# Retention begins in another order, the recurrence's outputs are made in halves, and the samples' tile is the last but one of every pair of column blocks

## The chip, the cores and the metric

The kernel runs on one core of one Trainium2 chip. The metric is the time of one execution in microseconds (us) on the device. Engines are named as in the profile: PE (TensorE, matmul), PEld (its weight loads), DVE (VectorE), ACT (ScalarE), POOL (GpSimd), SP (SyncE). SPq, ACTq and POOLq are DMA issues of those engines.

## What is computed

Two layers of a decoder run for a prompt of 1024 tokens and for 8 sample sequences of 8 tokens each, which share all weights.

```python
# layer 0
q, k, v, gates = split(rms_norm(x) @ w_in_even)      # 1024 -> 4096 columns
mix = concat(stick_breaking_attention(...), hgrn2(...)) * silu(gates)
x = x + mix @ w_out_even
# layer 1: retention, 4 heads, DK = 256, DV = 512, chunks of 128 tokens
q, k, v, g = split(rms_norm(x) @ w_in_odd)           # 1024 -> 6144 columns
def step(S, inp):
    qc, kc, vc = inp
    o_inter = einsum('bhtk,bhkv->bhtv', qc, S) * q_decay
    scores = einsum('bhtk,bhsk->bhts', qc, kc) * intra_decay
    o_intra = einsum('bhts,bhsv->bhtv', scores, vc)
    S_new = chunk_decay * S + einsum('bhsk,bhsv->bhkv', kc * k_decay, vc)
    return S_new, o_inter + o_intra
y = x + (rms_norm(o) * silu(g)) @ w_out_odd
```

Outputs are y of both groups, the new rows of K and V, and the final matrix states of the recurrence (HGRN2) and of retention, for the prompt and for each sample sequence.

## The kernel before

Every engine's program is written out by hand, and semaphores order them. The parts follow each other: the even input projection, stick-breaking attention, the recurrence (`hgrn_now`), the odd block (`project_in_now`, which first makes the even output projection and then projects into q, k, v and g), and retention with its output projection (`retention_out`). Between two parts all engines meet, and none starts the next part before the last one is through.

**Projections.** Weights come in pairs of column blocks of 256 columns. For kinds "norm", "copy" and "silu_tm" (`BY_TOKEN`) a pair is made in nine units, one for each tile of tokens: eight of 128 prompt tokens and a last one with the 64 sample tokens (`NT - 1`). The unit of the samples takes 16 matmuls rather than 24, since the high and the low part of its 64 tokens share one stationary operand; DVE then copies the lower 64 rows (L749) and adds them to the upper ones (L751) before the unit is read. The last segment of the odd block is "silu_tm": ACT takes the silu (L590) and issues two DMAs to `g_tm` (L594). While it runs, SP loads what retention begins with (`Ahead.load`).

**Recurrence.** Four heads are worked in an interleaved order of levels. Next to the levels of later heads the `rest` of an earlier head runs as a generator, one piece after each level (`yield` ends a piece). For each head PE makes outputs of eight chunks (L1982, L1984), in two banks of four chunks (`hg_o`), once DVE has made all eight states (L1864, L1867); ACT squares both banks (L1770).

**Retention.** 32 steps n = 8 * head + chunk. In each step PE makes the output `rt_o` (three matmuls of scores, L2295, four instructions of state, L2389), the update `rt_u` (L2295), the scores and the turned keys two steps ahead (`rt_sckt`, L2303, L2305), turns the mix of the step before (L2316), at chunks 2 and 6 makes the samples' outputs (L2329, L2333), then the update of one sample sequence's state, also in `rt_u` (L2417, from the stacks `k_stack` and `v_stack`), and the output projection of two steps before (24 matmuls at L2357). DVE adds the updates to the state (L2592) and to the sample state (`rt_s`, L2608). The stacks are written by DMAs of eight rows each, three per sequence and kind, issued by ACT (L2485) and POOL (L2257). The beginning has work of its own: scores and turned keys of the samples (L2368, L2373), their keys rounded and split (L2494, L2577), their values rounded and split (L2496, L2580), and the first head's output weights rounded and split (L2479, L2553, L2251). `u[0]` and `u[1]` each carry first the prompt's update and then the sample's; each waits for DVE to have read the other.

## Time and profile before

| | |
|---|---|
| three runs, median (range) | 2096.43 us (2091.32 to 2098.95) |
| the profiled execution's own time, its span | 2092.8 us, 2091.0 us |
| mean granted TensorE clock | 0.945 of full speed |
| busy PE / DVE / ACT / POOL | 1895.7 / 862.2 / 522.1 / 594.2 us |
| odd projection ends, retention's first matmul | 1656 us, 1661.10 us after the start |

"Busy" is the time in which an engine worked, and the rest of the span is idle. The number in square brackets at the end of a row of the trace is the engine's idle time before it, with what ended it. PEclk 1.00 is the full clock, 0.50 half of it.

### The profile page before, as it was taken

Reading aid. Unit: us, or ns where it says so; the run is one execution under the profiler, and the core shown is the slowest. Engines: PE = TensorE matmul, PEld = TensorE weight load, DVE = VectorE, ACT = ScalarE, POOL = GpSimd, SP = SyncE. Lnnn points to the kernel's source line nnn. Section 1 sums busy time; section 2 is a strip of 40 time slices with the busy share of each in tenths; the row PEclk is TensorE's granted clock in tenths of the full one; section 3 lists DMA queues with packets and bytes.
Section 4 is the critical chain, followed back from the end, with each engine's and each line's share of the span. In section 5 each row is a group of like instructions: output and inputs, shape, how many; then the busy total and the mean of one; then the engine's idle time right before and its main releaser. Section 6 shows DMA issues by size and latency. Waiting matters only on the chain. (4 is left out here: it accounts for less than half of the span.)

```text
span 2091.0 us, 31333 instructions
## 1 busy us (share of the span) xinstructions
PE 1895.7 (91%) x11538; PEld 1524.9 (73%) x11538; DVE 862.2 (41%) x1480; ACT 522.1 (25%) x1133; POOL 594.2 (28%) x532
## 2 busy tenths in 40 slices
PE   6999999967787786586999999999999879999998
PEld 5789998944454554475889999888888747777776
DVE  3551000047787445673435443111000055656564
ACT  5210110145565432242430000000111133323231
POOL 3332222025565201513033322222231052212130
PEclk9999999978988998598999999999999889999999
DMA  4233222152233265615433333222224387655643
GB/s 149 90 105 106 93 107 93 45 166 76 71 115 100 87 197 151 193 48 184 156 112 107 90 94 103 89 88 88 89 92 133 99 242 218 208 191 170 204 131 126
DMA packets 210238, 261.57 MB, mean 125 GB/s; under 512 B 24260, under 2 KB 150916, under 8 KB 209860
## 3 DMA queue, kind: packets, MB, share of 16 engines
q1 hardware_dynamic: 154436, 199.53, 30.7%
q10 hardware_dynamic: 53680, 55.14, 8.1%
q0 software_dynamic: 2000, 5.25, 0.8%
q8 instruction: 80, 1.31, 0.3%
q14 instruction: 42, 0.34, 0.1%
HBM read 176.10 MB, written 81.40 MB: 123 GB/s over the span
## 5 line engine op out<-in xcount | busy, mean ns | idle before, releaser
L419 PE MATMUL odd_bank<-odd_w_hi,odd_h_hi 128*128 128x512 f32 x576 | 224.1, 389 | 0.0
L419 PE MATMUL odd_bank<-odd_w_lo,odd_h_hi 128*128 128x512 f32 x576 | 224.1, 389 | 0.0
L419 PE MATMUL odd_bank<-odd_w_hi,odd_h_lo 128*128 128x512 f32 x512 | 199.2, 389 | 0.0
L367 POOL CAST odd_w_hi<-odd_raw 128x1024 fp32r<-128x1024 f32 x48 | 51.4, 1071 | 333.3 <-PE odd_bank L419 309.6
L419 PE MATMUL odd_bank<-odd_h_hi,odd_w_hi 128*128 128x362 f32 (+1 forms) x384 | 126.0, 328 | 1.8 <-POOL odd_w_lo L369 1.8
L419 PE MATMUL odd_bank<-odd_h_lo,odd_w_hi 128*128 128x362 f32 (+1 forms) x384 | 126.1, 328 | 0.0
L419 PE MATMUL even_bank<-even_h_hi,even_w_lo 128*128 128x362 f32 (+1 forms) x384 | 126.0, 328 | 0.0
L419 PE MATMUL even_bank<-even_h_hi,even_w_hi 128*128 128x362 f32 (+1 forms) x384 | 125.9, 328 | 0.0
L419 PE MATMUL even_bank<-even_h_lo,even_w_hi 128*128 128x362 f32 (+1 forms) x384 | 125.8, 328 | 0.0
L419 PE MATMUL odd_bank<-odd_h_hi,odd_w_lo 128*128 128x362 f32 (+1 forms) x384 | 125.0, 326 | 0.0
L419 PEld LDWEIGHTS odd_bank<-odd_w_hi,odd_h_hi 128*128 128x128 f32 x576 | 108.1, 188 | 22.4
L419 PEld LDWEIGHTS odd_bank<-odd_w_lo,odd_h_hi 128*128 128x128 f32 x576 | 108.1, 188 | 22.3
L419 PE MATMUL even_bank<-even_w_hi,even_h_hi 128*128 128x512 f32 x288 | 113.8, 395 | 5.0 <-DVE even_head_n L763 4.4
L369 POOL TENSOR_TENSOR odd_w_lo<-odd_raw,odd_w_hi 128x1024 fp32r<-128x1024 f32 x48 | 115.7, 2411 | 3.9
L419 PE MATMUL even_bank<-even_w_lo,even_h_hi 128*128 128x512 f32 x288 | 113.0, 392 | 0.0
L419 PEld LDWEIGHTS odd_bank<-odd_w_hi,odd_h_lo 128*128 128x128 f32 x512 | 96.1, 188 | 20.0
L1067 POOL CAST ap_k_hi<-first_place 128x512 fp32r<-128x512 f32 (+3 forms) x96 | 48.3, 503 | 198.4 <-DVEq L1208 133.5
L2357 PE MATMUL rt_y<-rt_w_hi,rt_m_hi 128*128 128x512 f32 x256 | 103.3, 403 | 0.0
L419 PE MATMUL even_bank<-even_w_hi,even_h_lo 128*128 128x512 f32 x256 | 100.6, 393 | 0.0
L367 POOL CAST even_w_hi<-even_raw 128x1024 fp32r<-128x1024 f32 x32 | 34.0, 1063 | 232.0 <-PE even_bank L419 193.4
L2357 PE MATMUL rt_y<-rt_w_hi,rt_m_lo 128*128 128x512 f32 x256 | 99.9, 390 | 0.0
L2357 PE MATMUL rt_y<-rt_w_lo,rt_m_hi 128*128 128x512 f32 x256 | 99.8, 390 | 0.0
(331 smaller groups left out, 4112.7 us busy)
## 6 DMA issues: line engine op xcount, KB each, us to landing
odd_raw<-in_w_in_odd SPq DMA_DIRECT2D x48, 512.0 KB, 3.9
even_raw<-in_w_in_even SPq DMA_DIRECT2D x32, 512.0 KB, 3.8
k_page<-in_cache_k SPq DMA_DIRECT2D x64, 256.0 KB, 3.1
v_page<-in_cache_v SPq DMA_DIRECT2D x64, 256.0 KB, 3.1
out_ret_sample<-rt_s SPq DMA_DIRECT2D x32, 512.0 KB, 3.2
ahead_place<-in_state_ret SPq DMA_DIRECT2D x24, 512.0 KB, 5.7
v_tm<-odd_shared ACTq DMA_DIRECT2D x64, 128.0 KB, 2.0
g_tm<-odd_shared ACTq DMA_DIRECT2D x64, 128.0 KB, 2.0
```

Source lines behind the costliest of these rows:

```text
L367: nc.gpsimd.tensor_copy(hi, r).then_inc(w_hi_done, 1)
L369: nc.gpsimd.tensor_tensor(lo, r, hi.bitcast(F32), ALU.subtract).then_inc(w_split, 1)
L419: mm = pe.matmul(out, stationary, moving, start=(j == 0), stop=(j == len(pairs) - 1))
L1067: nc.gpsimd.tensor_copy(k_hi[:, m, lo:NQ], sums[:, i % NX, lo:NQ]).then_inc(carry_hi, 1)
L2357: mm = pe.matmul(yp[half][:], a[:, r, :], b[:, r, cols], start=(r == 0 and j == 0), stop=(r == R - 1 and j == len(ops) - 1))
```

## The change

1. **The samples' tile.** Units 7 and 8 of a pair by tokens change places: the samples are unit 7, and the last unit is prompt tile 7 (`tile_of`).
2. **Recurrence.** PE makes the outputs in two pieces of four chunks, the first one piece of work earlier, and each waits for the states of its own chunks. ACT squares each half in the piece in which it is made.
3. **Loads ahead.** `Ahead.load` no longer loads three sample states (512 KB each). It loads the samples' q, k (256 KB each) and v (512 KB) and the first two of four rows of output weights (512 KB each), the latter into the tile that held raw weights, so it now also waits until those are split. SP loads the sample states and the other two rows of weights after the meeting.
4. **Retention's beginning.** The values of the samples come before their keys on ACT and DVE, step 1 is prepared before the stacks are issued, POOL prepares step 1 first, the first weights are rounded in step 1 rather than 0 and POOL splits its half in step 3 of its own program rather than 1.
5. **Sample states one step later.** The update of the sample state of step m (L2417, L2608) is made in step m + 1, and the last one after the last step. SP's stores and loads of sample states move with it.

```diff
+def tile_of(kind, u):
+    return {NT - 2: NT - 1, NT - 1: NT - 2}.get(u, u) if kind in BY_TOKEN else u
...
     def load(self, sp):
...
             sp.dma_start(v[:, n], v_tm[n * P:n * P + P, 0:DV]).then_inc(self.v_in[n], 16)
-            sp.dma_start(s0[n], state_in[n, 0].rearrange("(j k) v -> k j v", k=P)).then_inc(self.s0_in[n], 16)
+            if n == 0:
+                for dst, src in zip(self.samples(s1), (q_fm, k_fm)):
+                    sp.dma_start(dst, by_head(src)[1].rearrange("h p j t -> p h j t")).then_inc(self.smp_qk, 16)
+                sp.dma_start(v_s, v_tm[TP:T].rearrange("t (h n) -> t h n", n=DV)).then_inc(self.smp_v, 16)
         sp.dma_start(flat(q_dec), tables[:, 5 * P:9 * P]).then_inc(self.q_dec_in, 16)
+        for r in range(2):
+            sp.dma_start(self.raw[:, r, :], weight[r * P:r * P + P, :]).then_inc(self.raw_in[r], 16)
...
                 sp.wait_ge(staged, 12 * HC + 1)
+                sp.wait_ge(w_split, 2 * NBLK)
                 ahead.load(sp)
...
# hgrn_now, scalar
                 yield
                 yield
-                yield
                 squares(h, 0)
+                yield
                 squares(h, 1)
...
# hgrn_now, tensor
                 yield
-                yield
                 pe.wait_ge(q_moved, nth_move[h, NM - 1] + 1)
                 pe.wait_ge(placed, 6 * (h + 1))
                 pe.wait_ge(far_read, 3 * (h + 1))
-                pe.wait_ge(state_done, NCH * (h + 1))
                 for c in range(NCH):
+                    if c % 4 == 0:
+                        pe.wait_ge(state_done, NCH * h + c + 4)
...
                     if c % 4 == 3:
                         mm.then_inc(o_done, 1)
-                yield
+                        yield
...
# retention_out, sync
-            for dst, src in ((q_s, q_cols_s), (k_s, k_cols_s)):
-                sp.dma_start(dst, src.rearrange("h p j t -> p h j t")).then_inc(smp_qk, 16)
-            sp.dma_start(v_s[:], v_rows[TP:T]).then_inc(smp_v, 16)
+            load_s0(0)
             load_g(0)
-            load_g(1)
             for x in ahead.left_tm:
                 sp.wait_ge(x, LEFT)
             load_raw(0)
+            load_g(1)
+            load_s0(1)
...
-                sp.wait_ge(s1_done, J * (n + 1))
-                sp.dma_start(state_samples[c, h].rearrange("(j k) v -> k j v", k=P), s1[n % 2][:]).then_inc(s1_left[n % 2], 16)
-                if n % SEQS >= 2 and n + 2 < NSTEP:
-                    sp.wait_ge(o_done, unit_of["samples", n // SEQS] + 1)
-                    for x in (n + 2, n + 3, n + 4) if n % SEQS == 2 else (n + 4,):
-                        load_s0(x)
+                if n:
+                    store_samples(n - 1)
+                    if (n - 1) % SEQS and n + 3 < NSTEP:
+                        sp.wait_ge(o_done, unit_of["samples", (n - 1) // SEQS] + 1)
+                        for x in (n + 2, n + 3) if (n - 1) % SEQS == 1 else (n + 3,):
+                            load_s0(x)
...
# retention_out, tensor
+            def sample_states(m):
+                h, c = divmod(m, NCH)
+                if m < NCH:
+                    pe.wait_ge(stacked[m], NSTACK)
+                    pe.wait_ge(stacked_k[m], NSTACK)
+                grp, rows = c // SEQS, slice(c % SEQS * ROWS, c % SEQS * ROWS + 3 * LS)
+                for j in range(J):
+                    pe.wait_ge(state_done, J * min(m + 1, NSTEP - 1) + j + 1)
+                    if m == NSTEP - 1:
+                        pe.wait_ge(s1_done, J * (m - 1) + j + 1)
+                    pe.matmul(u[j][:], k_stack[rows, grp, h, j], v_stack[rows, grp, h], start=True, stop=True,
+                              tile_position=(c % SEQS * ROWS, 0)).then_inc(us_done, 1)
...
                 for j in range(J):
-                    if n:
-                        pe.wait_ge(s1_done, J * (n - 1) + j + 1)
+                    if n >= 2:
+                        pe.wait_ge(s1_done, J * (n - 2) + j + 1)
                     product(u[j][:], (kd_hi[:, i, j], kd_lo[:, i, j]), values).then_inc(u_done, 1)
...
+                if n:
+                    sample_states(n - 1)
                 for x in outs_in(n):
                     product_out(*x)
...
# retention_out, vector
+            decay_scores(0)
+            split_step(0)
...
+            dve.wait_ge(first_vs_hi, 1)
+            dve.tensor_tensor(vs_lo, v_s, vs_hi.bitcast(F32), ALU.subtract).then_inc(first_vs, 1)
+            decay_scores(1)
             for h in range(HC):
+                if h == HC // 2:
+                    split_step(1)
```

On PE, in the recurrence, the rows of head 1's outputs stood as follows before: `hg_near` and `hg_far` are levels of later heads, `hg_ku` is the update of the samples.

```order
L1972 MATMUL hg_ku<-hg_vx,hg_kd_tm 128x512 x2
L1930 MATMUL hg_far<-hg_qd,hg_k 32x32 x16
L1922 MATMUL hg_near<-hg_qd,hg_k 32x32 x34
L1982 MATMUL hg_o<-hg_scores,hg_v 128x128 x2
L1984 MATMUL hg_o<-hg_qd,hg_state 128x128
```

In the changed kernel they stand so, with the end of the first half and the beginning of the second:

```order
L1996 MATMUL hg_ku<-hg_vx,hg_kd_tm 128x512 x2
L1954 MATMUL hg_far<-hg_qd,hg_k 32x32 x16
L2006 MATMUL hg_o<-hg_scores,hg_v 128x128 x2
L2008 MATMUL hg_o<-hg_qd,hg_state 128x128
...
L1946 MATMUL hg_near<-hg_qd,hg_k 32x32 x34
L2006 MATMUL hg_o<-hg_scores,hg_v 128x128
L2008 MATMUL hg_o<-hg_qd,hg_state 128x128
```

Four chunks' outputs moved ahead of one level of a later head, and that level now stands between the halves.

On ACT, from its first instruction in retention, before (`rt_v_hi`, `rt_kd_hi`, `rt_scm_hi` prepare a step, `rt_y` here are the samples' keys, `rt_raw` their values):

```order
L2448 CAST rt_scm_hi<-ahead_place 128x128
L2494 ACTIVATE rt_y<-rt_y,rt_table_s 64x256 x4
L2496 CAST rt_raw<-rt_v_s 64x2048
L2485 DMA rt_v_stack<-rt_raw 8x2048 x3
L2445 CAST rt_v_hi<-ahead_place 128x512
L2447 ACTIVATE rt_kd_hi<-rt_sckt,ahead_k_dec 128x256
L2448 CAST rt_scm_hi<-ahead_place 128x128
```

The same place in the changed kernel:

```order
L2496 CAST rt_scm_hi<-ahead_place 128x128
L2539 CAST rt_raw<-ahead_place 64x2048
L2544 ACTIVATE rt_y<-rt_y,rt_table_s 64x256 x4
L2493 CAST rt_v_hi<-ahead_place 128x512
L2495 ACTIVATE rt_kd_hi<-rt_sckt,ahead_k_dec 128x256
L2496 CAST rt_scm_hi<-ahead_place 128x128
L2533 DMA rt_v_stack<-rt_raw 8x2048 x3
```

The samples' values moved ahead of their keys, and step 1 ahead of the three DMAs of the first stack.

On PE, after the scores of step 2, before:

```order
L2305 MATMUL rt_sckt<-ahead_place 128x128 x2
L2417 MATMUL rt_u<-rt_v_stack,rt_k_stack 128x512 x2
L2295 MATMUL rt_o<-rt_v_hi,rt_scm_hi 128x512
L2295 MATMUL rt_o<-rt_v_lo,rt_scm_hi 128x512
L2295 MATMUL rt_o<-rt_v_hi,rt_scm_lo 128x512
L2389 MATMUL rt_o<-rt_state,ahead_place 128x512 x2
```

and in the changed kernel, where the first sample state stands behind the whole of step 1:

```order
L2343 MATMUL rt_sckt<-ahead_place 128x128 x2
L2333 MATMUL rt_o<-rt_v_hi,rt_scm_hi 128x512
L2333 MATMUL rt_o<-rt_v_lo,rt_scm_hi 128x512
L2333 MATMUL rt_o<-rt_v_hi,rt_scm_lo 128x512
L2442 MATMUL rt_o<-rt_state,ahead_place 128x512 x2
...
L2354 MATMUL rt_tr<-ahead_place,rt_og 128x128 x4
L2387 MATMUL rt_u<-rt_v_stack,rt_k_stack 128x512 x2
```

The first product from the stacks moved behind step 1's output, update, scores and turn.

## Rows read from the trace of the kernel before

**Rows 1.** The page: busy time of each engine.

```profile
PE 1895.7 (91%) x11538; PEld 1524.9 (73%) x11538; DVE 862.2 (41%) x1480; ACT 522.1 (25%) x1133; POOL 594.2 (28%) x532
```

**Rows 2.** Stretches: PE, PEld, DVE, ACT, POOL busy (count), PEclk, DMA share, GB/s.

```profile
880.00:882.00 2.00, 0.53 (x2) 0.56 (x3) 1.89 (x6) 0.00 (x0) 0.00 (x0) 0.50 0.00 0
928.00:930.00 2.00, 1.07 (x9) 1.10 (x10) 1.93 (x6) 0.00 (x0) 0.11 (x1) 1.00 0.11 33
1661.00:1706.00 45.00, 28.44 (x127) 18.60 (x127) 23.30 (x38) 18.86 (x39) 24.23 (x31) 0.73 0.89 247
1800.00:2060.00 260.00, 260.00 (x1230) 187.00 (x1228) 154.97 (x253) 75.69 (x202) 55.68 (x43) 1.00 0.50 163
```

**Rows 3.** PE's waits: for whom, us in total, times, longest.

```profile
PE hg_o L1982 <- DVE hg_state L1867: 9.8, 4, 3.5
PE rt_sckt L2303 <- DVE rt_kd_lo L2529: 6.6, 1, 6.6
PE rt_u L2417 <- DMA rt_v_stack<-rt_raw: 5.7, 1, 5.7
PE rt_sckt L2303 <- PEq L178: 5.0, 1, 5.0
PE rt_u L2368 <- DMA rt_s<-k_fm: 2.9, 1, 2.9
PE rt_u L2295 <- DVE rt_s L2608: 1.3, 1, 1.3
```

**Rows 4.** Recurrence, head 0, in order of time (PE and DVE): start, us, instructions.

```profile
876.88 1.11 DVE L1867 SCALAR_TENSOR_TENSOR hg_state<-hg_state,first_place,hg_o 128x128 f32<-128x128 f32 x3
877.16 0.80 PE L1922 MATMUL hg_near<-hg_qd,hg_k 128*32 128x32 f32 x63
879.84 1.49 DVE L1867 SCALAR_TENSOR_TENSOR hg_state<-hg_state,first_place,hg_o 128x128 f32<-128x128 f32 x4
881.47 1.19 PE L1982 MATMUL hg_o<-hg_scores,hg_v 128*128 128x128 f32 x4 [3.51 <-DVE hg_state L1867]
887.46 1.15 PE L1935 MATMUL hg_far<-hg_qd,hg_k 128*64 128x64 f32 x16
```

**Rows 5.** Recurrence, head 2 on PE: first output, and what follows the last.

```profile
928.93 0.68 PE L1982 MATMUL hg_o<-hg_scores,hg_v 128*128 128x128 f32 x4 [2.23 <-DVE hg_state L1867]
932.36 1.02 PE L1942 MATMUL hg_ss<-hg_sq,hg_ones 128*128 128x512 f32 x2
```

**Rows 6.** From the odd projection's last unit to retention's first matmul, in order of time.

```profile
1656.10 0.69 DVE L749 COPY ahead_place<-odd_bank 64x512 f32<-64x512 f32 x1 [45.64 <-PE odd_bank L419]
1657.56 0.59 ACT L590 ACTIVATE odd_shared<-odd_bank 64x512 f32<-64x512 f32 x1 [4.48 <-DVE odd_bank L751]
1661.10 1.19 PE L2303 MATMUL rt_sckt<-ahead_place 128*128 128x128 f32 x4 [5.03 <-PEq L178]
```

**Rows 7.** Retention's beginning, in order of time: the rows that the schedule uses.

```profile
1669.84 1.55 ACT L2494 ACTIVATE rt_y<-rt_y,rt_table_s 64x256 fp32r<-64x256 f32 x4 [5.25 <-PE rt_y L2373]
1671.28 1.90 ACT L2496 CAST rt_raw<-rt_v_s 64x2048 fp32r<-64x2048 f32 x1
1673.21 2.28 DVE L2580 TENSOR_TENSOR rt_raw<-rt_v_s,rt_raw 64x2048 fp32r<-64x2048 f32 x1
1675.59 2.61 ACTq L2485 DMA_DIRECT2D rt_v_stack<-rt_raw  x3
1679.89 1.19 PE L2303 MATMUL rt_sckt<-ahead_place 128*128 128x128 f32 x4 [6.58 <-DVE rt_kd_lo L2529]
1687.18 1.21 PE L2417 MATMUL rt_u<-rt_v_stack,rt_k_stack 24*128 24x512 f32 x2 [5.67 <-DMA rt_v_stack<-rt_raw]
1706.10 0.50 PE L2357 MATMUL rt_y<-rt_w_hi,rt_m_hi 128*128 128x512 f32 x1
```

**Rows 8.** DMA issues in retention's beginning: count, KB each, median us from issue to landing.

```profile
rt_k_stack<-rt_y POOLq DMA_DIRECT2D x3, 32.0 KB, 6.1
rt_s<-in_state_ret SPq DMA_DIRECT2D x1, 512.0 KB, 16.0
```

More of the change, by code:

```diff
@@ L157, in load, with samples @@
             sp.dma_start(v[:, n], v_tm[n * P:n * P + P, 0:DV]).then_inc(self.v_in[n], 16)
-            sp.dma_start(s0[n], state_in[n, 0].rearrange("(j k) v -> k j v", k=P)).then_inc(self.s0_in[n], 16)
+            if n == 0:
+                for dst, src in zip(self.samples(s1), (q_fm, k_fm)):
+                    sp.dma_start(dst, by_head(src)[1].rearrange("h p j t -> p h j t")).then_inc(self.smp_qk, 16)
+                sp.dma_start(v_s, v_tm[TP:T].rearrange("t (h n) -> t h n", n=DV)).then_inc(self.smp_v, 16)
         sp.dma_start(flat(q_dec), tables[:, 5 * P:9 * P]).then_inc(self.q_dec_in, 16)
+        for r in range(2):
+            sp.dma_start(self.raw[:, r, :], weight[r * P:r * P + P, :]).then_inc(self.raw_in[r], 16)
+    def samples(self, s1):
+        return (s1[:, j, :].rearrange("p (h j t) -> p h j t", h=HC, t=TS) for j in range(2))
 def project_in(nc, tag, *args):
@@ L198, in project_in_now @@
         eps = sb("eps", [P, 1])
-        raw = sb("raw", [P, 2, KD // 2, WBLK])
+        raw = sb("raw", [P, 2, KD // 2, WBLK]) if even else ahead.raw[:].rearrange("p s (c n) -> p s c n", n=WBLK)
         w_hi = sb("w_hi", [P, NSLOT, KD, WBLK], F32R)
@@ L572, in act_unit @@
                 slot_left = it * (32 * UNITS[kind] // NSTAGE) + 32 * ((at["tm"] + u) // NSTAGE) + 16
-                ready = (full, this) if u < NT - 1 or kind not in BY_TOKEN else (folded, it + (at["tm"] // NT + 1) + 1)
+                ready = (full, this) if t < NT - 1 or kind not in BY_TOKEN else (folded, it + (at["tm"] // NT + 1) + 1)
                 if kind == "norm":
@@ L745, in dve_unit @@
                 slot_left = it * (32 * UNITS[kind] // NSTAGE) + 32 * ((at["tm"] + u) // NSTAGE) + 16
-                if kind in BY_TOKEN and u == NT - 1:
+                if kind in BY_TOKEN and t == NT - 1:
                     dve.wait_ge(full, this)
@@ L2015, in project_out @@
         return
-    q_fm, k_fm, v_tm, _, state_in, _, _, _, consts = args = _held.pop("retention")
+    q_fm, k_fm, v_tm, *_, consts = args = _held.pop("retention")
     with nc.cleanup_on_exit(), ExitStack() as ctx:
-        ahead = Ahead(nc, ctx, q_fm, k_fm, v_tm, state_in, consts["ret_p"])
+        ahead = Ahead(nc, ctx, q_fm, k_fm, v_tm, consts["ret_p"], weight)
         project_in_now(nc, "odd", ahead, *_held.pop("odd"))
@@ L2068, in retention_out @@
         state = sb("state", [P, J, DV])
-        s0 = s0 + [sb("s0", [P, J, DV])[:]]
-        s1 = [sb(f"s1{i}", [P, J, DV]) for i in range(2)]
+        s0 = [sb(f"s0{i}", [P, J, DV]) for i in range(SEQS)]
+        s1 = [sb("s1", [P, J, DV])[:], s1_odd]
         ss, rs = sb("ss", [P, 2]), sb("rs", [P, 2])
@@ L2257, in stack_keys, with prepare @@
                     pool.dma_start(k_stack[stack_rows(seq, part), grp].bitcast(F32), ks[rows].bitcast(F32)).then_inc(stacked_k[seq], 16)
-            for n in range(NSTEP):
+            def prepare(n):
                 h, c = divmod(n, NCH)
@@ L2268, in _ @@
                 nc.gpsimd.tensor_tensor(v_lo[:, n % 2], v[:, n % NV], v_hi[:, n % 2].bitcast(F32), ALU.subtract).then_inc(v_split, 1)
+            prepare(0)
+            for n in range(NSTEP):
+                if n == 0:
+                    pool.wait_ge(table_in, NTABLE)
+                    pool.wait_ge(ahead.q_dec_in, 16)
+                    prepare(1)
+                elif n > 1:
+                    prepare(n)
                 if n == 0:
@@ L2409, in _ @@
                     sample_outputs(h, c // SEQS)
-                if n < NCH:
-                    pe.wait_ge(stacked[n], NSTACK)
-                    pe.wait_ge(stacked_k[n], NSTACK)
-                grp, rows = c // SEQS, slice(c % SEQS * ROWS, c % SEQS * ROWS + 3 * LS)
-                for j in range(J):
-                    pe.wait_ge(state_done, J * n + j + 1)
-                    pe.matmul(u[j][:], k_stack[rows, grp, h, j], v_stack[rows, grp, h], start=True, stop=True,
-                              tile_position=(c % SEQS * ROWS, 0)).then_inc(us_done, 1)
+                if n:
+                    sample_states(n - 1)
                 for x in outs_in(n):
@@ L2552, in split_weights, with sample_states @@
                     dve.wait_ge(w_rounded, R * h + r + 1)
-                    dve.tensor_tensor(w_lo[:, r, :], raw_of(h)[:, r, :], w_hi[:, r, :].bitcast(F32), ALU.subtract).then_inc(w_split_d, 1)
+                    dve.tensor_tensor(w_lo[:, r, :], raw_of(h, r), w_hi[:, r, :].bitcast(F32), ALU.subtract).then_inc(w_split_d, 1)
+            def sample_states(m):
+                h, c = divmod(m, NCH)
+                dve.wait_ge(s0_in[c % SEQS], 16 * (m // SEQS + 1))
+                if m == 1:
+                    dve.wait_ge(first_qd, 1)
+                if m >= 2:
+                    dve.wait_ge(s1_left[m % 2], 16 * (m // 2))
+                for j in range(J):
+                    dve.wait_ge(us_done, J * m + j + 1)
+                    dve.scalar_tensor_tensor(s1[m % 2][:, j], s0[c % SEQS][:, j], gamma[h] ** LS, u[j][:], ALU.mult, ALU.add).then_inc(s1_done, 1)
             def add(h, t):
@@ L2598, in _ @@
                     split_mix(step_before)
-                if n == 0:
+                if n:
+                    sample_states(n - 1)
+                if n == 1:
                     split_weights(0)
-                dve.wait_ge(s0_in[c % SEQS], 16 * (n // SEQS + 1))
-                if n == 1:
-                    dve.wait_ge(first_qd, 1)
-                if n >= 2:
-                    dve.wait_ge(s1_left[n % 2], 16 * (n // 2))
-                for j in range(J):
-                    dve.wait_ge(us_done, J * n + j + 1)
-                    dve.scalar_tensor_tensor(s1[n % 2][:, j], s0[c % SEQS][:, j], gamma[h] ** LS, u[j][:], ALU.mult, ALU.add).then_inc(s1_done, 1)
                 if n % SEQS == 2:
```

107 lines of the change are left out of this document (59 added, 48 removed).

## Prediction, made before the changed kernel was run

> **What bounds the kernel.** I read the page first: PE works for 1895.7 us of the span [rows 1], so a gain is either matmul work removed, which the change does not do, or idle time and lost clock of PE. The list of PE's waits comes next, since it says where that idle time is, and the change touches six of its lines [rows 3]: 9.8 us in the recurrence, four times for states, and 5.0, 2.9, 6.6, 5.7 and 1.3 us around retention's beginning. The stretches confirm it: from 1661 to 1706 us PE is busy for 28.44 of 45 us at a mean clock of 0.73, and from 1800 to 2060 us it is busy for all 260 us at clock 1.00 [rows 2]. So retention has nothing to give after its beginning, and PE is what a new wait there would lengthen. Last I read each of these places in order of time [rows 4 to 7].
>
> **The samples' tile: 1.5 us.** The last unit of the odd block was the samples'. PE is through at 1656.1, then DVE copies and adds, and ACT can take the silu only at 1657.56; retention's first matmul is at 1661.10 [rows 6]. With a prompt tile last, ACT takes the silu at 1656.1, since the fold has been done 5 us earlier, beside PE's last unit. The two DMA issues behind it and the meeting stay. The meeting moves by 1657.56 - 1656.10 = 1.5 us (bounds 1.2 and 1.8, since the silu is now of 128 rather than 64 rows and the two DMAs are larger; ACT was the last engine to arrive by the order of these rows). In the other pairs the fold has six banks of slack, and PE's list holds no wait for it, so they give nothing. If the fold were late there, PE would wait for a bank, up to 1.4 us for a pair; the nine-unit pairs before had the same fold and no such wait. SP's new wait is for the split of the last weights, which PE itself needs before the last pair of nine units; SP's 18 DMAs ahead of the meeting hide behind that pair. Should they not, each us late moves the meeting by one.
>
> **The recurrence: 7.5 us.** For head 0 PE stood still for 3.51 us until 881.47, and its outputs then took until 887.46, that is 6.0 us [rows 4]. For head 2, at clock 1.00, the same outputs took from 928.93 to 932.36, 3.4 us [rows 5]; at 880 to 882 the clock was 0.50 [rows 2]. So head 0 lost 3.5 us of waiting and 2.6 us of clock. Now the first half, 7 of 15 products or 1.6 us at full clock, can start when the first four states are made, at 876.88 + 1.11 = 878.0. Then the near level, 0.8 us, and the second half when the last state is made, at 879.84 + 1.49 = 881.3, for 1.8 us. It ends at 883.2 rather than 887.46 if the clock stays up: 4.2 us. If the clock falls all the same, both halves take about 1.8 times as long, the first ends near 880.9, the second near 885.5, and the gain is 2.0. Head 1 waited about as long (of the 9.8 us in four waits 3.51 and 2.23 are heads 0 and 2, and the short rest of 0.5 is head 3); I give it 0.8 to 3.2 us, as its clock is not in my rows. Head 2: the first half fits beside the states, and of its wait of 2.23 about half goes, since the second half must still wait for the eighth state: 1.1. Head 3: 0.5. The sum is 4.4 to 9.0, and I take 7.5, nearer the top, since no gap of over 2 us is left, and after head 2's gap of 2.23 the clock was 1.00. DVE gets a level's result later by the first half (1.6 us); behind head 0's outputs PE was the busy engine, so that is covered. If the cover is gone, the shift comes back as a DVE wait (a rival, below).
>
> **Retention's beginning: 12 us.** I follow its waits in PE's order, on the trace's time with the meeting's 1.5 us left out. Times without a row are my estimates, laid end to end from the durations of [rows 7].
> - The samples' q and k are loaded ahead: the wait of 2.9 [rows 3] goes. PE does scores 0, samples' scores and turned keys, scores 1 without a stop, and the products of step 0 end near 1670.5.
> - Scores 2 waited until 1679.89 for step 1's split on DVE [rows 7], which stood behind the samples' keys (1.55 on ACT, about as much on DVE), their values (1.90, then 2.28) and, on ACT, three DMA issues (2.61) [rows 7]. Now the values are cast while PE makes the samples' turned keys (to about 1666.5) and split by about 1668.8; the keys follow on ACT until about 1668; step 1 is split at about 1670.7. PE waits 0 to 0.5 us instead of 6.6.
> - Step 1's output now waits for the state of step 0, which DVE copies behind the second half of the samples' keys: about 1 us, new.
> - The first product from the stacks waited until 1687.18, 9 us behind the last issue of 1675.59 + 2.61 [rows 7]. The stack of values is now issued from about 1670 to 1672.5. The stack of keys stays where it was, near 1673.6 to 1675.2, since POOL still needs DVE's last key; with 6.1 us to landing [rows 8] it is there at about 1681.3. PE comes to it at about 1678, behind step 1. Left: 3.5 us of 5.7 (bounds 0 and 9).
> - Step 2's update waits for the first sample state (before: 1.3 us). It stands on DVE behind the split of a mix which ACT rounds only behind a stack; 0 to 2 us, I take 1.3, no change.
> - The weights: ACT rounds them in step 1, about 1682.5 to 1686.5, POOL's two halves end near 1690.5. The first output projection reads them last; PE comes there near 1693, so they are covered with some 3 us. Without that cover each us late is a us lost, once.
>
> Idle before: 16.5 us (2.9 + 6.6 + 5.7 + 1.3), which agrees with 45 - 28.44. Idle after: about 0.3 + 1 + 3.5 + 1.3 = 6.1, so 10.4 less. The clock was 0.73 here; with two long gaps fewer I give back 1.6 us of it (bounds 0 and 3; the gap of 3.5 before the stacks can still cost as much as head 0's did, 2.6). Sum 12.0, bounds 7 and 15.
>
> On the stacks: by the Trainium skill, DMA: Bandwidth & Descriptors, section Queues, rings and completion order, each DMA engine goes round robin between the queues that hold work for it. By this the stacks, on the queues of ACT and POOL, would not stand behind SP's megabytes, and the wait of 3.5 would be 0. The 9 us from last issue to the product [rows 7] speak against it as the whole story, and the sum goes by them.
>
> **Sample states a step later: 0.** In full steps each update is read and overwritten in the same order as before, the sample's product only belongs to the step before. One pair of products (1.21 us at half clock [rows 7], less at full) leaves the beginning and comes back after step 31; the work is unchanged. The last store, 512 KB, is issued some 20 us before the end, beside the last projections. It costs nothing unless it lands last.
>
> **Sum.** 1.5 + 7.5 + 12.0 + 0 = 21.0 us off the profiled execution's own 2092.8 gives 2071.8. That execution is 3.6 us below the median of the three runs, so for the median I say 2096.4 - 21.0 = **2075.4 us**. A change under 0.5% (10.5 us) is what a measurement of this kernel can hardly tell from none.
>
> **Rivals.**
> - *The stacks still land at 1687.2.* SP's loads are nearly as many (5.75 MB against 6.25 before the stacks), and a sample state took 16.0 us to land there [rows 8]. Then the wait is 5.7 us longer than I take: 15.3 off, 2081. Against it: the issue is 5.7 us earlier. Chance 0.16.
> - *The halves are absorbed.* DVE's levels come later by the first half, PE then waits for them, and the clock falls as before: the recurrence gives 2 rather than 7.5. 15.5 off, 2081. For it: DVE is busy almost without a stop between heads; against it: PE has no waits there but the four for states. Chance 0.12.
> - *Both*: 9.8 off, 2086.6, within 0.5%. Chance 0.08.
> - *The stacks are there when PE comes*, the round robin above as a mechanism of this kernel: 3.5 us more, 24.5 off, 2072. Chance 0.07.
> - *Slower: the fourth sample state of each group.* It is now loaded in step 4g + 4, behind that step's store, and PE reads it in step 4g + 6. That leaves at least a whole step, about (2091 - 1706) / 32 = 12 us. Should it land as slowly as in the beginning, 16.0 us [rows 8], seven groups would each wait 4 us, 28 in all, which eats the gain; from 12 + 31.5 / 7 = 16.5 us on the kernel is slower by over 0.5%, and at 17 us it takes about 2110. Against it: DMA was busy for 0.50 of 1800 to 2060, not 0.89 [rows 2]. Chance 0.04.
>
> The forecast as it stands has 0.53, with a range of its own of 2069 to 2081. **Numbers.** Faster by over 0.5%: 0.53 + 0.16 + 0.12 + 0.07 = 0.88. Within: 0.08. Slower: 0.04. The range reaches from 2066 (the round robin's 2072, less the 5 us between the lowest run and the median) to 2086 (both first rivals).
>
> **What would show it.** After: PE's gap at the meeting is 3.5 rather than 5.03. The four waits for states sum to 3 to 5 us instead of 9.8, with clock 1.00 over the outputs of heads 0 and 1. No wait for the samples' k; the wait for `rt_kd_lo` under 1; a wait for a stack of 3 to 4 us; the first output projection about 12 us earlier after the first matmul than 1706.10 - 1661.10 = 45.0 less one pair. PE stays busy without a stop from there to the end. Wrong would be: a new wait of PE for `hg_near`'s inputs, a wait for `rt_w_lo` before the first projection, or waits for the sample states in every eighth or fourth step.

## The result, and the profile after

| | median | runs (range) | ratio to before (95% interval) |
|---|---|---|---|
| before | 2094.25 us | 10 (2090.76 to 2098.95) | |
| changed | 2088.14 us | 10 (2085.08 to 2093.76) | 0.9967 (0.9953 to 0.9982) |

The forecast was a gain of 21.0 us, to 2075.4 us. The medians lie 6.1 us apart, and the ratio makes it 6.9 us (3.8 to 9.8). The time is over the range that was given (2066 to 2086), and within 0.5% of before, a case that had a chance of 0.08. The profiled execution took 2085.6 us, with a span of 2083.8 us and a mean clock of 0.949.

PE's waits in the changed kernel, to be held against [rows 3] (for whom, us in total, times, longest):

```profile
PE rt_sckt L2341 <- DMA ahead_place<-k_fm: 9.0, 1, 9.0
PE rt_u L2387 <- issue: 5.8, 1, 5.8
PE hg_o L2006 <- DVE hg_state L1891: 4.2, 5, 1.3
PE rt_sckt L2341 <- PEq L198: 3.3, 1, 3.3
```

The recurrence's 9.8 us have become 4.2, the meeting's 5.0 have become 3.3. The wait of 6.6 us for `rt_kd_lo` and that of 2.9 us for the samples' k are gone from the top of the list, and one of 9.0 us that before did not have stands first: the scores of step 4 wait for the keys of step 4. That it is the scores of step 4 follows from the order of time on PE: L2341 stands there for steps 0, 1, 2, 3 and 4 in turn (start, us, instruction, in brackets the idle time ahead of it):

```profile
1652.33 0.68 PE L2341 MATMUL rt_sckt<-ahead_place 128*128 128x128 f32 x4 [3.30 <-PEq L198]
...
1656.57 0.75 PE L2341 MATMUL rt_sckt<-ahead_place 128*128 128x128 f32 x4
...
1661.47 0.68 PE L2341 MATMUL rt_sckt<-ahead_place 128*128 128x128 f32 x4 [1.86 <-DVE rt_kd_lo L2580]
...
1663.66 1.96 PE L2442 MATMUL rt_o<-rt_state,ahead_place 128*128 128x512 f32 x4 [0.59 <-DVE rt_state L2654]
...
1666.83 0.61 PE L2341 MATMUL rt_sckt<-ahead_place 128*128 128x128 f32 x4
...
1673.93 1.19 PE L2387 MATMUL rt_u<-rt_v_stack,rt_k_stack 24*128 24x512 f32 x2 [5.84 <-issue]
...
1690.85 1.22 PE L2341 MATMUL rt_sckt<-ahead_place 128*128 128x128 f32 x4 [8.99 <-DMA ahead_place<-k_fm]
...
1698.96 0.50 PE L2410 MATMUL rt_y<-rt_w_hi,rt_m_hi 128*128 128x512 f32 x1
```

From the first matmul to the first output projection it takes 1698.96 - 1652.33 = 46.6 us, where before took 45.0 [rows 7], although one pair of products has left this stretch. The idle time is 1.9 + 0.6 + 5.8 + 9.0 = 17.3 us, where before had 16.5. The same stretches as [rows 2] (PE, PEld, DVE, ACT, POOL busy, PEclk, DMA share, GB/s):

```profile
880.00:882.00 2.00, 1.28 (x73) 1.17 (x66) 1.89 (x6) 0.54 (x1) 0.00 (x0) 1.00 0.00 0
928.00:930.00 2.00, 2.00 (x20) 1.87 (x18) 1.56 (x3) 1.63 (x3) 0.00 (x0) 1.00 0.28 89
1652.00:1699.00 47.00, 29.38 (x126) 17.67 (x126) 23.04 (x38) 19.58 (x41) 25.38 (x31) 0.71 0.89 233
1800.00:2060.00 260.00, 260.00 (x1213) 188.49 (x1213) 152.95 (x252) 74.92 (x199) 50.09 (x40) 1.00 0.52 165
```

In retention's beginning PE is at the same clock as before, 0.71 against 0.73, and DMA as full, 0.89 in both. After it nothing is lost: from the first output projection to the end both traces take 384.8 to 384.9 us. What the keys were waiting for is told by the chain of work that ended last, cut to this stretch (start, us, what):

```profile
1656.65 0.33 SPq L2188
...
1658.68 1.02 SPq L2208
...
1665.34 1.71 SPq L2201
...
1669.98 2.12 SPq L2184
...
1672.14 18.66 DMA ahead_place<-k_fm
...
1690.85 1.22 PE rt_sckt L2341 x4
```

From 1656.65 to 1672.14 the chain runs through SP, which waits for no semaphore: it issues one DMA behind the other. Most of that time goes to two sample states (L2196), residual tiles (L2208) and the samples' gates (L2201), the last in 8 issues of 64 KB of which one takes 1.71 us. Only then comes the key of step 4 (L2184), and it takes 18.66 us to land. In the kernel before, the same key landed 4.2 us behind its issue, and PE came to it later. SP's rows and PE's scores of step 4 there:

```profile
1691.28 0.41 SPq L2215 DMA_DIRECT2D out_ret_sample<-rt_s  x1
...
1693.12 0.47 SPq L2159 DMA_DIRECT2D ahead_place<-k_fm  x1
```

```profile
1701.40 0.60 PE L2303 MATMUL rt_sckt<-ahead_place 128*128 128x128 f32 x4
```

Before, SP stood for 8.7 us at the store of the first sample state, until 1691.28, and DMA had little left to do when the key was issued (a share of 0.31 from 1690 to 1692 us). Counted from retention's first matmul, the key was issued at 32.0, there at 36.2 and wanted at 40.3 us. In the changed kernel it was issued at 19.8, there at 38.5 and wanted at 29.5 us (1681.86). So it was issued earlier than before and landed 2.3 us later than before, but PE wanted it 10.8 us sooner.

### The profile page after: what moved, and what is told of

The parts are those of the page before. It is cut to its first block and busy times, and to the rows that moved or that the text cites. A ratio compares the mean times of both kernels' runs of the same rounds, so it can differ in the third digit from the quotient of the medians.

```text
span 2083.8 us, 31335 instructions
## 1 busy us (share of the span) xinstructions
PE 1893.4 (91%) x11538; PEld 1518.7 (73%) x11538; DVE 860.5 (41%) x1480; ACT 522.4 (25%) x1133; POOL 596.6 (29%) x532
## 5 line engine op out<-in xcount | busy, mean ns | idle before, releaser
L388 POOL CAST odd_w_hi<-ahead_raw 128x1024 fp32r<-128x1024 f32 x48 | 51.4, 1071 | 334.5 <-PE odd_bank L440 312.7
L440 PE MATMUL even_bank<-even_h_lo,even_w_hi 128*128 128x362 f32 (+1 forms) x384 | 125.8, 328 | 0.0
L390 POOL TENSOR_TENSOR odd_w_lo<-ahead_raw,odd_w_hi 128x1024 fp32r<-128x1024 f32 x48 | 115.8, 2414 | 3.8
```

The lines of the kernel that those rows point to most:

```text
L388: nc.gpsimd.tensor_copy(hi, r).then_inc(w_hi_done, 1)
L390: nc.gpsimd.tensor_tensor(lo, r, hi.bitcast(F32), ALU.subtract).then_inc(w_split, 1)
L440: mm = pe.matmul(out, stationary, moving, start=(j == 0), stop=(j == len(pairs) - 1))
```

## The experiments

Ten kernels were run. Each ratio is that to the kernel before on the same chip, and "us off" is how much less than before that makes. A table first; "recurrence" is from the first `hg_near` to the last `hg_ss` on PE, "gap" PE's idle time at the meeting, "beginning" from retention's first matmul to the first output projection, all of the one profiled execution of each.

| kernel | recurrence | gap | beginning | ratio (95% interval) | us off |
|---|---|---|---|---|---|
| before | 125.8 | 5.0 | 45.0 | | |
| changed | 115.0 | 3.3 | 46.6 | 0.9967 (0.9953 to 0.9982) | 6.9 |
| halves alone | 118.0 | 5.0 | 47.0 | 0.9967 (0.9953 to 0.998) | 6.9 |
| tile alone | 126.2 | 3.3 | 46.1 | 0.9985 (0.997 to 1.0001) | 3.1 |
| halves and tile | 117.4 | 3.3 | 45.8 | 0.9956 (0.9942 to 0.9969) | 9.2 |
| beginning alone | 126.2 | 5.0 | 47.7 | 1.0002 (0.9989 to 1.0016) | -0.4 |
| beginning alone, loads in another order | 122.3 | 5.0 | 33.7 | 0.9929 (0.9915 to 0.9943) | 14.9 |
| changed, keys of step 4 early | 115.3 | 3.3 | 33.4 | 0.9917 (0.9893 to 0.9941) | 17.4 |
| the same, other loads later | 116.4 | 3.3 | 34.5 | 0.9891 (0.9868 to 0.9915) | 22.8 |
| the same, 1.75 MB held back | 115.2 | 3.3 | 33.1 | 0.9908 (0.9885 to 0.9932) | 19.3 |
| later, first stacks covered | 115.1 | 3.3 | 34.9 | 0.9912 (0.9888 to 0.9936) | 18.4 |
| held back and covered | 116.2 | 3.3 | 33.0 | 0.9912 (0.989 to 0.9935) | 18.4 |

### The recurrence's halves alone

```diff
-                pe.wait_ge(state_done, NCH * (h + 1))
                 for c in range(NCH):
+                    if c % 4 == 0:
+                        pe.wait_ge(state_done, NCH * h + c + 4)
...
                     if c % 4 == 3:
                         mm.then_inc(o_done, 1)
-                yield
+                        yield
```

> Of the change only the recurrence's outputs in halves (two places of the recurrence), the rest as before. Theory: in the changed kernel the recurrence took 110.4 us from its first far level to its last output, and 121.2 before, so the halves alone give about 10.8 us: ratio to before 0.9948, the four waits for states sum to about 4 us, and the clock is 1.00 over the outputs of heads 0 and 1. Rival: part of these 10.8 us comes from elsewhere (the attention stage ended 1.9 us later in the changed kernel, which moves the recurrence's first measured point); then the halves alone give 7 to 9 us, ratio 0.9957 to 0.9967.

Measured: ratio 0.9967, 6.9 us (4.2 to 9.9 from the interval), and 7.8 us in the trace. The four waits for states of [rows 3] have become 4.2 us and the clock is full over the outputs of heads 0 and 1, as the theory had it; in size the rival is nearer. Of the 10.8 us by which the changed kernel's recurrence is shorter, 1.9 lie ahead of head 0's outputs: it began at 829.43 against 827.51 us, and yet head 0's states were made at the same time (876.85 and 876.88). Over all the traces of the table the eight with the halves have a recurrence of 115.0 to 118.0, mean 116.1 us, and the four without have 122.3 to 126.2, mean 125.1. The difference of the means is 9.1 us, and a single pair of traces is off by a few us. The clock is a part of that: from 860 to 880 us it was 0.67 before, 0.74 in the changed kernel and 0.58 here, and the first half of head 2's outputs ran at 0.63 rather than 0.39 us for the same matmuls in this trace.

### Retention's beginning alone

> Of the change only retention's beginning (loads ahead, order of preparation, sample states a step later), without the halves and with the samples' tile last as before. Theory: the beginning gives nothing, since what it saves on DVE and ACT comes back as a wait of about 9 us for the keys of step 4: from retention's first matmul to the first output projection 46 to 47 us, and the whole 0 to 3 us slower than before, ratio 1.000 to 1.0015. Rival: the beginning gave the predicted 12 us and another part loses it: ratio 0.994.

The kernel is the change without its first two parts. PE's waits there:

```profile
PE rt_sckt L2330 <- DMA ahead_place<-k_fm: 9.6, 1, 9.6
PE rt_sckt L2330 <- PEq L190: 5.0, 1, 5.0
PE rt_u L2376 <- issue: 4.7, 1, 4.7
```

The theory holds in its main point: 47.7 us (46 to 47 were said), 9.6 of them for the keys of step 4, and a ratio of 1.0002. The part that was to give 12 us gives nothing, and it does so by itself; an earlier start of retention has no share in it.

### The keys of step 4 issued early

```diff
                     if n == 0:
                         load_g(2)
                         load_s0(2)
                         load_s0(3)
+                        sp.wait_ge(kt_done, 2)
+                        sp.wait_ge(qd_done, qd_until(1))
+                        load_qk(1 + NQ)
                         load_y(0)
+                        sp.wait_ge(v_split, 2)
+                        load_v(1 + NV)
                         load_gs(0, 0)
                         load_y(1)
                         load_gs(0, 1)
```

and step 1 no longer issues them.

> The changed kernel, with SP's loads of q, k and v of step 4 issued in step 0 ahead of the residual tiles and the samples' gates, which are read later. Theory (order of the queue): k of step 4 stood behind 2 MB that nobody needed yet; its wait of 9.0 us falls under 2 us, the sample states land in time, and from retention's first matmul to the first output projection it takes 38 to 40 us instead of 46.7; 7 to 9 us faster than the changed kernel, ratio to before 0.992 to 0.9935. Rival (bandwidth): the 16 DMA engines are full from 1657 to 1695 us, so that another load is late in the place of this one (the fourth sample state or the stacks): the stretch stays at 44 to 47 us, and the time within 2 us of the changed kernel, ratio 0.996 to 0.997.

The same bytes are loaded, in another order. PE's waits from 1645 to 1760 us:

```profile
PE rt_u L2393 <- issue: 6.3, 1, 6.3
PE rt_sckt L2347 <- PEq L198: 3.3, 1, 3.3
PE rt_sckt L2347 <- DMA ahead_place<-k_fm: 2.2, 1, 2.2
```

The wait of 9.0 us is gone, and no sample state is late in its place. The beginning takes 33.4 instead of 46.6 us, where 38 to 40 was said: 13.3 less, though the wait was 9.0. The rest is mostly clock; the other waits changed by -1.2 us (`rt_kd_lo`) and +0.5 us (stacks). From the first product of the stacks to the first projection the changed kernel took 1698.96 - 1673.93 = 25.0 us, 16.0 without the wait; here it takes 1685.03 - 1673.76 = 11.3. The ten us in which the scores of step 4 and what follows are made, of this kernel and then of the changed one (columns as in [rows 2]):

```profile
1680.00:1690.00 10.00, 10.00 (x61) 6.25 (x60) 8.45 (x12) 3.22 (x10) 5.94 (x6) 1.00 0.99 256
```

```profile
1690.00:1700.00 10.00, 9.15 (x41) 4.06 (x42) 2.73 (x6) 3.05 (x8) 3.48 (x5) 0.61 0.43 140
```

Behind the long wait PE worked at 0.61, without it at 1.00. The ratio of 0.9917 (theory: 0.992 to 0.9935) lies apart from that of the changed kernel. So for this wait it was the order of one queue, and not the bandwidth: DMA is no less full (1.01 from 1652 to 1685 us). The 2.2 us that are left belong to the keys of step 5, which SP issued behind its wait for the split weights, since the residual tile that needs their place stands ahead of them:

```profile
1682.59 0.33 SPq L2208 DMA_DIRECT2D ahead_raw<-y  x1
1683.01 0.39 SPq L2184 DMA_DIRECT2D ahead_place<-q_fm  x1
1683.45 0.42 SPq L2184 DMA_DIRECT2D ahead_place<-k_fm  x1
```

After its first projection this trace needs 388.9 us to its end, the changed kernel 384.8. The 2.2 us are the only wait of PE over 0.2 us in it, and from 1695 to 1705 us its clock was 0.83, so the wait cost 4.1 us in all.

### Other loads later as well

```diff
-                        load_y(1)
-                        load_gs(0, 1)
...
-                if n < NCH - 3:
-                    if n == 1:
+                if n == 2:
+                    load_gs(0, 1)
+                if 1 <= n < NCH - 2:
+                    if n == 2:
                         sp.wait_ge(w_split_d, R // 2)
                         sp.wait_ge(w_split_p, R // 2)
-                    load_y(n + 2)
+                    load_y(n + 1)
+                if n == 0:
+                    load_y(1)
```

> As the one before, and the residual tile 1 and the gates of the samples' second group moved behind step 0 and 2, the later residual tiles by a step, so that 0.75 MB less stand in the queue before the stacks. Theory (order of the queue): as with the one before, and 0 to 2 us more since the loads of step 5 are not held behind the wait for the split weights: stretch of 37 to 40 us. Rival (bandwidth): fewer bytes in the first 20 us shorten the wait for the first stack, 5.8 us in the changed kernel, to under 3 us, and this one is 3 us or more faster than the one before.

The beginning takes 34.5 us, less than either side had said. The wait for the keys of step 5 is gone, as SP issued them at 1679.16, and this has the best median of all, 2073.90 us (2071.56 to 2075.84). By the ratio it takes 22.8 us less than before. Against the one before it the ratios, 0.9891 and 0.9917, are not told apart. The wait for the first stacks, which the rival wanted under 3 us, did not shrink:

```profile
PE rt_u L2395 <- issue: 6.7, 1, 6.7
PE rt_sckt L2349 <- PEq L198: 3.3, 1, 3.3
PE rt_sckt L2349 <- DVE rt_kd_lo L2588: 1.9, 1, 1.9
```

So what was moved here, issued from 1664 us on in the one before, did not stand in the stacks' way. What was issued ahead of them could still do so, and was tried next.

### The samples' tile alone

> Of the change only the samples' tile made last but one, the rest as before. Theory: the gap of PE at the meeting is 3.3 us instead of 5.03, 1.7 us less, and no pair of nine units loses anything: ratio to before 0.9992, which is not to be told from 1. Rival: the other pairs wait for the fold, up to 1.4 us for each; then 5 us or more slower, ratio over 1.002.

The gap is 3.30 us, as the theory had it, and from the recurrence's end to retention's first matmul it takes 705.9 us against 707.8 before, 2.0 less. Nothing comes back in the other pairs. The ratio of 0.9985 (0.997 to 1.0001) can't tell this from no change.

### 1.75 MB held back until the first stacks have landed

```diff
                     if n == 0:
                         load_g(2)
-                        load_s0(2)
-                        load_s0(3)
                         sp.wait_ge(kt_done, 2)
                         sp.wait_ge(qd_done, qd_until(1))
                         load_qk(1 + NQ)
-                        load_y(0)
                         sp.wait_ge(v_split, 2)
                         load_v(1 + NV)
+                        sp.wait_ge(stacked[0], NSTACK)
+                        sp.wait_ge(stacked_k[0], NSTACK)
+                        load_s0(2)
+                        load_s0(3)
+                        load_y(0)
```

> The kernel with the later residual tiles and gates, and SP waits in step 0, behind the loads of step 4, until the first stacks have landed, before it issues two sample states, a residual tile and gates (1.75 MB). Theory (contention): the first stacks land 9.4 us behind their last issue because the DMA engines are full at that time; with 1.75 MB held back they land in 3 to 5 us and the wait for the first product from them falls from 6.7 to 1 to 3 us; if the sample states then still come in time, 2 to 4 us faster than the kernel it starts from, ratio to before 0.987 to 0.9885. Rival (fixed cost): the stacks are slow by themselves, many packets from and to 8 rows; the wait stays at 5 us or more, and the sample states come late as well, 3 to 8 us slower than that kernel.

```profile
1662.35 1.58 POOL L2298 DMA_DIRECT2D rt_k_stack<-rt_y  x3 [1.72 <-DVE rt_y L2655]
```

```profile
1670.03 2.19 SPq L2196 DMA_DIRECT2D rt_s<-in_state_ret  x2
```

```profile
1670.05 0.70 PE L2397 MATMUL rt_u<-rt_v_stack,rt_k_stack 24*128 24x512 f32 x2 [2.56 <-issue]
1677.00 0.47 PE L2343 MATMUL rt_u<-rt_v_hi,rt_kd_hi 128*128 128x512 f32 x1 [1.96 <-DVE rt_s L2625]
```

SP, which here waits for the first stacks, goes on at 1670.03, and PE's product starts at 1670.05: so PE's wait, which the trace puts down to "issue", is the wait for the stacks. They are there 1670.05 - (1662.35 + 1.58) = 6.1 us behind POOL's last issue; in the changed kernel it was 1673.93 - (1662.94 + 1.58) = 9.4, and in the kernel with the later loads 10.2. The wait has fallen from 6.7 to 2.6 us. So the theory of contention holds for a part of it: the stacks are slowed by what SP has in flight, and 6.1 us (expected 3 to 5) they take by themselves or beside the loads that are left. Of the 4.1 us, 2.0 come back as the wait for the first sample state that the prediction had looked for. The beginning is 1.4 us shorter, and the 2 to 4 us of the theory are not seen: the whole is not told apart from the kernel that it starts from (0.9908 and 0.9891).

### The first stacks covered by the next step

```diff
-                if n:
-                    sample_states(n - 1)
+                if n > 1:
+                    sample_states(n - 1 if n > 2 else 0)
                 for x in outs_in(n):
                     product_out(*x)
+                if n == 2:
+                    sample_states(1)
```

on PE, and the same on DVE and for SP's stores.

> The kernel with the later residual tiles and gates, and the first sample state's product moved from step 1 into step 2, so that PE does not come to the first stacks before about 1685 us. Theory: its wait of 6.7 us goes, and as v of step 4 lands only at about 1684 to 1686, a part comes back as a wait for the loads of step 4 or for the sample states of step 2: 2 to 5 us gained, ratio to before 0.987 to 0.9882. Rival: the stacks' wait hid another one of the same length, the stretch to the first output projection stays at 34.5 us, and nothing is gained.

PE's waits from 1640 to 1760 us, without the meeting:

```profile
PE rt_sckt L2351 <- DMA ahead_place<-k_fm: 4.3, 1, 4.3
PE rt_sckt L2351 <- DVE rt_kd_lo L2592: 1.9, 1, 1.9
PE rt_o L2343 <- issue: 1.8, 1, 1.8
```

The rival holds: the beginning takes 34.9 us against 34.5, and the time is no better. PE now comes 4.3 us too early for the keys of step 4, which were issued at about 1659 us, behind two sample states, and land at 1677.2. The wait for the stacks had hidden this one.

Held back and covered, both together:

> The two before together: SP holds 1.75 MB back until the first stacks have landed, and their first product is in step 2. Theory (contention): with the stacks off PE's way, holding the sample states back only makes them late, and this one is 1 to 4 us slower than the one with the moved product alone. Rival: the waits are of the same loads in either order, and the two are within 1 us.

The theory missed: the beginning takes 33.0 us, 1.9 less than with the cover alone, since without the two sample states ahead of it the key is there in time, at most 15.3 us behind its issue (issued at 1656.96, scores of step 4 at 1672.29); then PE waits 2.4 us for one of those states. By the ratios (0.9912 both) the two are the same, as the rival had it. The six kernels with the keys early have beginnings of 33.0 to 34.9 us, whichever wait is moved about in them. That the amount loaded bounds them now is likely, with DMA at 1.01 (keys early) and 0.88 (held back) from 1652 to 1685 us, but no kernel that loads less was run.

### Two checks on the sum

> The change without retention's beginning: the recurrence's halves and the samples' tile on the kernel before. Theory (the parts add up, and the beginning as it was changed is worth nothing): 7 to 10 us faster than before, ratio 0.9952 to 0.9966, and the stretch from retention's first matmul to the first output projection stays at 45 to 47 us; so it is no slower than the whole change. Rival (the beginning does give something in the whole change, or takes something): ratio above 0.998, or below 0.994.

Ratio 0.9956, 9.2 us off (6.5 to 12.2), beginning 45.8 us: the theory holds. Against the whole change (6.9, 3.8 to 9.8) the intervals overlap, so whether the changed beginning costs the 1 or 2 us that its traces show is not settled.

> Retention's beginning alone on the kernel before, but with SP's loads in the order of the kernel with the later residual tiles and gates. Theory (the beginning's own steps are worth what was predicted once the loads of step 4 don't stand behind others): the stretch takes 33 to 36 us instead of 47.7, and it is 10 to 14 us faster than before, ratio 0.9933 to 0.9952. Rival (those kernels were faster for another reason, such as the earlier start of retention): ratio above 0.997.

33.7 us, and 14.9 us off (11.9 to 17.8), just beyond the 10 to 14 of the theory, whose rival falls. The gain is there without the halves and without the tile. The recurrence of this trace is 3.5 us shorter than before (122.3), though this kernel leaves it as before; what that is, and whether the other executions behind the 14.9 us have it too, is open.

## Why the prediction was wrong, step by step

**What bounds the kernel.** Half right. PE's idle time and clock decide, and PE is busy for 260 of 260 us after 1800. But the list of waits was that of the kernel before: what was gained lies in five of its six lines, and what was lost is a wait that stands in none of them.

**The samples' tile, 1.5 us.** Right: the gap shrank by 5.03 - 3.30 = 1.7, within 1.2 to 1.8, and the fold made no pair wait.

**The recurrence, 7.5 us.** Right in its mechanism and about right in size, with a premise that does not always hold. The steps for head 0 can be followed in order of time (DVE, then PE, against [rows 4]):

```profile
876.85 1.11 DVE L1891 SCALAR_TENSOR_TENSOR hg_state<-hg_state,first_place,hg_o 128x128 f32<-128x128 f32 x3
879.81 1.49 DVE L1891 SCALAR_TENSOR_TENSOR hg_state<-hg_state,first_place,hg_o 128x128 f32<-128x128 f32 x4
```

```profile
878.11 0.68 PE L2006 MATMUL hg_o<-hg_scores,hg_v 128*128 128x128 f32 x4 [0.78 <-DVE hg_state L1891]
...
881.35 0.49 PE L2006 MATMUL hg_o<-hg_scores,hg_v 128*128 128x128 f32 x2 [0.72 <-DVE hg_state L1891]
...
883.34 1.15 PE L1959 MATMUL hg_far<-hg_qd,hg_k 128*64 128x64 f32 x16
```

The first half starts at 878.1 (said: 878.0), the second at 881.35 (881.3), and they end near 883.3 (883.2), against 887.46 before, with the clock at 1.00 where it was 0.50. The waits sum to 4.2, within 3 to 5. The size is 6.9 by the ratio of the halves alone and 9.1 by the mean over the traces, against bounds of 4.4 and 9.0. What was sized too low in the changed kernel's own trace is head 1, given 0.8 to 3.2. Its first output, of before and of the changed kernel:

```profile
907.68 1.20 PE L1982 MATMUL hg_o<-hg_scores,hg_v 128*128 128x128 f32 x4 [3.52 <-DVE hg_state L1867]
```

```profile
899.71 0.68 PE L2006 MATMUL hg_o<-hg_scores,hg_v 128*128 128x128 f32 x4 [0.78 <-DVE hg_state L1891]
```

Head 0's outputs end 887.46 - 883.34 = 4.1 us earlier, head 1's begin 8.0 us earlier, so head 1 has brought 3.9 before its first output, and its own wait was 3.52 us and at half clock, like head 0's. The premise was that the clock stays up since no gap of over 2 us is left. In the changed kernel it did so at head 2, after a wait of 1.25 us (0.68 us for the first four matmuls); in the halves alone it did not, after the same wait (0.87, and 0.63 for the next ones).

**Retention's beginning, 12 us. This is the step that failed**, and in it one sum: "Idle after: about 0.3 + 1 + 3.5 + 1.3 = 6.1". I walked PE's order through steps 0 to 2 and asked of each product what it waits for on ACT, DVE and POOL and which stack; the list ends with the weights. Scores of step 4 stand in step 2, and their keys are issued by SP. The wait for them was put at nothing without a reason. The part had counted SP's bytes (5.75 MB against 6.25), but only for the stacks. By item:

| wait | before | said | measured |
|---|---|---|---|
| samples' k | 2.9 | 0 | 0 |
| `rt_kd_lo` before scores 2 | 6.6 | 0.3 | 1.9 |
| state of step 0 | 0 | 1 | 0.6 |
| first stacks | 5.7 | 3.5 | 5.8 |
| step 2's update | 1.3 | 1.3 | 0 |
| keys of step 4 | 0 | not in the sum | 9.0 |

Without the last line the idle time is 8.3 us, 8.2 less than before, where 10.4 was said. Of the clock, 1.6 us were to come back, and nothing did: 0.71 against 0.73. PE came to scores 2 sooner than laid out, since its clock from 1650 to 1660 was 0.83, and not 0.50 as from 1660 to 1670 in the kernel before, so the split on DVE, in time by the plan (9.0 us behind the first matmul, said 9.6), was late for it. The stacks landed 9.4 us behind their last issue, not 6.1. The miss on the stacks is within its bounds (0 and 9); 1.9 us for `rt_kd_lo` is outside 0 to 0.5, by little. The 9.0 us had no bounds: they cost themselves and the clock behind them, about 13.3 us in all as the early keys show. With them taken away the beginning gives 45.0 - 33.4 = 11.6 us in the trace, one pair of products included, where 12.0 was said; and the time is 17.4 us off before, 22.8 in the better version, where 21.0 was said.

**The stacks and the round robin.** The rival that they are there when PE comes did not happen. Nor did the first rival as it was priced. From the last issue the stacks took as long as before (9.4 and 9.0 us), but counted from retention's first matmul they were there at 21.6 us, between the 20.2 of the sum and the 26.1 of that rival. The wait of 5.8 us is 2.3 longer than the 3.5 of the sum, not 5.7 longer, and alone it would have given about 2078. Holding back SP's loads moved their landing from 10.2 to 6.1 us behind the issue. By the Trainium skill, DMA: Bandwidth & Descriptors, section Issuing engines are not separate DMA queues, transfers of SP, ACT and POOL run on the same 16 DMA engines and interleave, whichever issued them. The trace agrees: behind POOL's last issue the first stacks took 10.2 us with 1.75 MB more of SP's in flight, and 6.1 us without.

**Why the key was late twice.** Counted from retention's first matmul it was issued 12.5 us later than it could be (19.8 against 7.3 in the kernel with early keys), and then took 18.66 us, where in the kernel before it took 4.2. By the Trainium skill, DMA: Bandwidth & Descriptors, section Queues, rings and completion order, a DMA engine takes the descriptors of a ring in ring order. The traces agree: issued at 1658.89 behind two sample states the key still took 18.3 us (the covered kernel, to 1677.24), and without those in front at most 15.3 (held back and covered).

**Sample states a step later, 0 us.** Right for full steps: no wait for them, and PE is busy for 260 of 260 us. The slower rival did not occur. At the beginning it was not neutral: the store of the first sample state, at which SP stood until 1691.28 before, is now a step later, so that SP issued the loads of step 4 into a full queue.

**Chances.** The first rivals changed the size of a wait that was already in my list, and the slower one was a new wait for a load that the change itself moves. None was a new wait for a load that the change does not touch but issues at another time and behind others, and so 0.08 was left for what came.

## What to carry to other kernels

When loads are moved from before a stage into its beginning, walk the queue of the engine that issues them as carefully as that of PE: for each load that steady state needs, ask what is now issued ahead of it and when its consumer comes. A load can be issued earlier than before and still be late, if its queue is fuller and its consumer comes sooner. Put loads in a shared queue in the order in which they are read; here this alone was worth 13 us in a stretch of 47, without a byte less. And when one wait is taken away from a stretch where DMA is full, look for the next load behind it before counting the gain: the wait for the stacks was hiding one of the same kind.

## What the hardware showed that was not expected

- An issue on SP is not of constant length. In the changed kernel a 64 KB issue took 0.4 to 0.6 us at 1660 and up to 1.71 us at 1665, the eight together 7.1 us, and the q of step 4 took 2.12 us; all that stands behind in SP's program is late with it. The bytes that SP has in flight do not explain it alone. In the kernel before, the last four issues of 64 KB took 1.94 us, with 6.0 MB issued in the 11.3 us ahead of them; in the changed kernel they took 5.02 us, with 5.5 MB issued in 10.8 us. What differs is that ACT and POOL were issuing the stacks at the same time; that this is the cause was not tested.
- With DMA full the rate differed by a factor of four. From 1652 to 1685 us of the changed kernel, in 40 slices:

```profile
DMA  0179999999999999999999999999999999999999
GB/s 0 10 273 366 291 268 370 412 410 355 375 369 245 330 325 377 286 308 226 298 229 214 196 283 248 199 186 174 176 112 224 257 242 92 112 144 138 127 160 246
```

From 1676 to 1684 us the queues of ACT and POOL, which carry the stacks of eight rows, took 30% of the DMA engines' time, and the mean was 161 GB/s; from 1684 to 1692 us they took 4%, and it was 285. Other small loads, such as the samples' gates, were in flight too, and which of them slows the rate was not separated.
- PE worked at a clock of 0.61 behind a wait of 9.0 us and at 1.00 in the same work without it, so that wait was worth about 13.3 us. A wait of 2.2 us cost 4.1.
